# An eleventh buffer slot for expert weights, filled before the attention layer's projection weights

### Which function is being tuned?

```python
for l in range(2):                                   # first_block
    h = rmsnorm(x, g[0])
    y = even_mixer(h, ...) if l % 2 == 0 else odd_mixer(h, ...)
    x = x + rmsnorm(y, g[1])
    x = x + rmsnorm(square(relu(rmsnorm(x, g[2]) @ w1[l])) @ w2[l], g[3])
# second_block
z = modulate(rms_norm(x, g_norm1), sh1, sc1) @ w_in          # 10 blocks of 512 columns
merged = gate_a * (moba_attention(q, k, v) @ w_pa) + gate_b * (short_gated_conv(xb, bg, cg) @ w_pb)
x = x + ga1 * (merged @ w_o)
h2 = modulate(rms_norm(x, g_norm2), sh2, sc2)
# per token: one group of 8 experts, two experts in it; each expert e of 32:
#   (silu(xb @ w1[e]) * (xb @ w3[e])) @ w2[e]        w1, w3: 1024 x 512, w2: 512 x 1024
x = x + ga2 * hierarchical_moe(h2, ...)
```

### What was edited?

There is an eleventh slot, a tile of 16 KB in each partition. Its memory comes from GpSimd's descriptor ring, which is set to 1024. Expert block 0 goes there, and SyncE issues its load behind the last load of the second MLP and ahead of the third block's projection weights, with no wait. The nine events that let blocks 0 to 9 go now let blocks 1 to 10 go. From block 11 on a load waits for the group of block j - 11. Some semaphores are merged in pairs, with the same order of waits (two of these merges are shown; the other two, of the gate rows and of the router's rows, have the same form).

```diff
-MOE_SLOTS = (6, 7, 3, 1, 9, 5, 4, 2, 0, 8)
+MOE_SLOTS = (10, 6, 7, 3, 1, 9, 5, 4, 2, 0, 8)
 NSLOT = len(MOE_SLOTS)
...
         AR = sb("arena", P, AR_END)
+        W10 = sb("early_weights", P, BW)
...
+            if s == WSLOTS + 6:
+                return W10[:, :]
...
             mlp_loads(1, B_MLP1)
+            expert_load(0)
             for b in range(8):
                 load(B_IN2_AT[b], n_type(A["w_in_2"][0], b * NB))
...
             sp.wait_ge(sem("block_used"), B_PB + 1)
-            expert_load(0)
             expert_load(1)
+            expert_load(2)
             sp.wait_ge(sem("block_used"), B_IN2_AT[9] + 1)
-            expert_load(2)
             expert_load(3)
+            expert_load(4)
             sp.wait_ge(sem("part_sum"), len(SEVEN))
-            expert_load(4)
+            expert_load(5)
             sp.wait_ge(sem("merged"), 2)
-            expert_load(5)
+            expert_load(6)
             sp.wait_ge(sem("mg_T"), 3)
-            expert_load(6)
+            expert_load(7)
             for c in range(2):
                 sp.wait_ge(sem("block_used"), B_WO + c + 1)
-                expert_load(7 + c)
+                expert_load(8 + c)
             sp.wait_ge(sem("h2_raw"), 4)
-            expert_load(9)
+            expert_load(10)
             round_loads(NSLOT, 0)
...
-            last.then_inc(sem("acol_raw"), 1)
+            last.then_inc(sem("ml_rows_raw"), 1)
...
-            last.then_inc(sem("mrow_raw"), 1)
+            last.then_inc(sem("ml_rows_raw"), 1)
...
-    nc = bacc.Bacc("TRN2", target_bir_lowering=False, num_devices=1)
+    nc = bacc.Bacc("TRN2", target_bir_lowering=False, num_devices=1, dynamic_dma_scratch_size=1024)
```

More of the change, by code:

```diff
@@ L1370, in _ @@
             act.wait_ge(sem("gates_raw"), 1)
-            act.wait_ge(sem("gate_b"), 1)
+            act.wait_ge(sem("gate_dve"), 1)
             a(GR[:, 0, :], PS[0:4, 7, 0:T], ACT.Tanh, bias=G4[:, 2:3], scale=1.0 / GCAP).then_inc(sem("g_tanh"), 1)
@@ L1387, in _ @@
             finish(B_OD_IN + 2, 2 * NB)
-            act.wait_ge(sem("g_m"), 1)
+            act.wait_ge(sem("gate_dve"), 2)
             a(GR[:, 6, :], GR[:, 5, :], ACT.Exp, scale=-1.0).then_inc(sem("gates_done"), 1)
@@ L1486, in _ @@
                   PS[:, 6 + half, :].rearrange("t (p k) -> t p k", k=KT), ACT.Copy).then_inc(sem("h2_rows"), 1)
-            act.wait_ge(sem("r_shift"), 1)
+            act.wait_ge(sem("r_rows"), 1)
             a(ST[:, 80:88], ST[:, 72:80], ACT.Exp).then_inc(sem("r_exp"), 1)
-            act.wait_ge(sem("r_diff"), 1)
+            act.wait_ge(sem("r_rows"), 2)
             a(ST[:, 98:100], ST[:, 96:98], ACT.Exp).then_inc(sem("r_exp"), 1)
@@ L1854, in _ @@
             dve.wait_ge(sem("gate_in"), 48)
-            tell(v.tensor_scalar(G4[:, 2:4], G4[:, 0:2], 1.0 / GCAP, None, ALU.mult), "gate_b", 1)
+            tell(v.tensor_scalar(G4[:, 2:4], G4[:, 0:2], 1.0 / GCAP, None, ALU.mult), "gate_dve", 1)
             link(v.memset(CRv[:, :, 0:3], 0.0))
@@ L1865, in _ @@
             link(v.tensor_tensor_scan(GR[:, 4, :], GR[:, 3, :], GR[:, 3, :], 0.0, ALU.max, ALU.max))
-            tell(v.tensor_tensor(GR[:, 5, :], GR[:, 1, :], GR[:, 4, :], ALU.add), "g_m", 1)
+            tell(v.tensor_tensor(GR[:, 5, :], GR[:, 1, :], GR[:, 4, :], ALU.add), "gate_dve", 2)
             col_sums(B_OD_IN + 3)
@@ L1883, in _ @@
             part_sums(B_OD_IN + 3, 3 * NB)
-            dve.wait_ge(sem("acol_raw"), 1)
+            dve.wait_ge(sem("ml_rows_raw"), 1)
             link(v.tensor_copy(ST[:, 112:128], PS[:, 4, 0:16]))
-            dve.wait_ge(sem("mrow_raw"), 1)
+            dve.wait_ge(sem("ml_rows_raw"), 2)
             for h in range(4):
@@ L2064, in _ @@
             tell(v.tensor_tensor(ST[:, 72:80].rearrange("p (t g) -> p t g", t=TT), gl, colb(ST[:, 64:66], NG),
-                                 ALU.subtract), "r_shift", 1)
+                                 ALU.subtract), "r_rows", 1)
             sel = st(64, TT, EG, NG)
@@ L2075, in _ @@
             first_max(le, EG, ST[:, 68:70], h2)
-            tell(v.tensor_tensor(ST[:, 96:98], ST[:, 68:70], ST[:, 66:68], ALU.subtract), "r_diff", 1)
+            tell(v.tensor_tensor(ST[:, 96:98], ST[:, 68:70], ST[:, 66:68], ALU.subtract), "r_rows", 2)
             link(v.tensor_tensor(st(384, TT, EG), h1, h2, ALU.add))
```

### Where does the old version spend its time?

One profiled execution on the slowest core, in us unless ns is written; L12 is line 12 of the kernel. 1 busy time (PEld: TensorE's weight loads), 2 busy tenths in 40 slices (PEclk: granted clock), 3 DMA queues, 4 the chain that ended last, 5 costly groups with the idle time before them and its releaser, 6 DMA issues.

```text
span 1499.3 us, 13537 instructions
## 1 busy us (share of the span) xinstructions
PE 1280.9 (85%) x5779; PEld 787.5 (53%) x5779; DVE 552.3 (37%) x718; ACT 216.0 (14%) x371; POOL 84.2 (6%) x77
## 2 busy tenths in 40 slices
PE   8999999999999999999999989999755645646646
PEld 5856747885446754888445778655312212212212
DVE  6488412555344732255435484414100101001001
ACT  2411311110011411111002124113100000000000
POOL 0048100000010001000001200000000000000000
PEclk9999999999999999999999999999968868878878
DMA  9533335884443333686543433477799999999997
GB/s 346 173 112 113 112 134 207 313 300 168 168 169 112 112 124 129 225 291 241 186 180 112 161 120 113 164 329 292 306 427 429 427 428 427 429 428 428 428 426 265
DMA packets 93614, 376.84 MB, mean 251 GB/s; under 512 B 6992, under 2 KB 7664, under 8 KB 81648
## 3 DMA queue, kind: packets, MB, share of 16 engines
q1 hardware_dynamic: 92960, 373.84, 64.3%
q0 software_dynamic: 576, 2.10, 0.4%
q10 hardware_dynamic: 16, 0.00, 0.0%
HBM read 374.88 MB, written 1.05 MB: 251 GB/s over the span
## 4 chain that ended last, share of the span: by engine, by line
PE 67%; DMA 21%; DVE 5%; ACT 2%; SPq 1%; issue 1%; POOL 1%; DVEq 0%; POOLq 0%; ACTq 0%
PE PS L880 15%; PE PS L890 13%; PE PS L679 11%; PE PS L721 8%; DMA weights<-in_w 8%; PE PS L662 7%; PE PS L1114 5%; DMA proj_rows<-in_w 5%; DMA arena<-in_w 4%; DMA normalised<-in_w 4%; PE PS L1150 2%; PE PS L622 1%; SPq L484 1%; PE PS L849 1%; POOL stats L541 1%
## 5 line engine op out<-in xcount | busy, mean ns | idle before, releaser
L880 PE MATMUL PS<-normalised,weights 128*128 128x256 f32 x1024 | 221.5, 379 | 2.6 <-DVE normalised L1560 2.6
L880 PEld LDWEIGHTS PS<-normalised,weights 128*128 128x128 f32 x1024 | 194.4, 190 | 29.4 <-DVE normalised L1560 3.1
L1114 PE MATMUL PS<-weights,x_rows 128*32 128x512 f32 x400 | 142.3, 718 | 68.6 <-DMA proj_rows<-in_w 35.7
L890 PE MATMUL PS<-weights,arena 128*128 128x512 f32 x384 | 167.4, 592 | 0.0
L1114 PE MATMUL PS<-arena,x_rows 128*32 128x512 f32 x304 | 114.9, 718 | 58.8 <-DMA weights<-in_w 57.9
L679 PE MATMUL PS<-weights,normalised 128*128 128x256 f32 x696 | 155.2, 380 | 2.9 <-DVE weights L1610 2.1
L679 PEld LDWEIGHTS PS<-weights,normalised 128*128 128x128 f32 x696 | 131.2, 190 | 24.7 <-issue 6.1
L721 PE MATMUL PS<-weights,arena 128*128 128x512 f32 x288 | 125.1, 593 | 5.0 <-issue 4.1
L662 PE MATMUL PS<-weights,normalised 128*128 128x512 f32 x288 | 125.4, 593 | 1.0 <-ACT normalised L1301 0.8
L890 PEld LDWEIGHTS PS<-weights,arena 128*128 128x128 f32 x384 | 73.0, 190 | 91.0 <-issue 90.9
L2126 DVE TENSOR_TENSOR x_rows<-x_rows,PS 128x512 f32<-128x512 f32 x8 | 8.4, 1046 | 298.3 <-PE PS L1114 298.3
(11 more groups left out here) (328 smaller groups left out, 1433.4 us busy)
## 6 DMA issues: line engine op xcount, KB each, us to landing
weights<-in_w SPq DMA_DIRECT2D x36, 2048.0 KB, 29.9
weights<-in_mlp_w SPq DMA_DIRECT2D x32, 2048.0 KB, 7.7
arena<-in_w SPq DMA_DIRECT2D x29, 2048.0 KB, 30.1
proj_rows<-in_w SPq DMA_DIRECT2D x18, 2048.0 KB, 30.1
proj_rows<-in_w_ada SPq DMA_DIRECT2D x12, 2048.0 KB, 7.9
weights<-in_ev_w_in SPq DMA_DIRECT2D x10, 2048.0 KB, 9.0
weights<-in_w_in SPq DMA_DIRECT2D x10, 2048.0 KB, 7.9
normalised<-in_w SPq DMA_DIRECT2D x9, 2048.0 KB, 32.5
```

Of the source, the lines that this page charges most:

```text
L880: last = mm(PS[:, 4 + 2 * h + j // 2, (j % 2) * T:(j % 2 + 1) * T], wn(s)[:, k, j * P:(j + 1) * P], HT[:, k, :], start=(k == 0), stop=(k = ...
L890: last = mm(PS[:, bank, :], lhs[:, k0 + i, rows], rhs[:, i, :], start=(g == 0 and i == 0), stop=(g == NGRP - 1 and i == 1))
L1114: last = mm(PS[CAP * x:CAP * (x + 1), 4 + kind, :], XG[:, k, CAP * x:CAP * (x + 1)], w[:, k, :], start=(k == 0), stop=(k == KT - 1), tile_ ...
```

### How long did it take before?

| | |
|---|---|
| median of 3 runs | 1502.88 us (1502.25 to 1502.93) |
| the profiled execution | 1501.08 us, span 1499.3 us |
| TensorE, busy | 1280.9 us, 85% of the span |
| VectorE / ScalarE / GpSimd, busy | 552.3 / 216.0 / 84.2 us |
| HBM read | 374.88 MB, 251 GB/s over the span |
| chain that ended last | PE 67%, DMA 21%, DVE 5%, ACT 2%, SPq 1% |
| GpSimd's four transfers `proj_rows<-in_norm_g`, 512 KB each | 4.9 us median to landing |

### What was expected?

The prediction took the kernel to be bound by expert-weight transfers at 428 GB/s from 1058.56 us to about 1487 us. Its sum was 1502.9 - 4.9 - 0.4 = 1497.6 us, with a range of 1496.2 to 1499.2 us.

### What happened to the run time?

The edit hardly moved the run time (-0.35%).

| | before | after |
|---|---|---|
| median, 7 runs each | 1501.40 us (1500.09 to 1502.93) | 1496.52 us (1495.06 to 1498.45) |
| ratio to before, 95% interval | | 0.9965 [0.9955, 0.9975] |
| the profiled execution | 1501.08 us, span 1499.3 us | 1495.06 us, span 1493.3 us |

The change makes the kernel faster by 4.9 us (1501.40 - 1496.52). That is 0.33% of the median before; the ratio in the table, which has the interval, puts it at 0.35%. The base moved too: the three runs shown ahead of the prediction had a median of 1502.88 us, the seven have 1501.40 us.

A forecast was written before the change was run, and what follows sets the result against it.

The forecast's parts named there:

- One block less in the stream: Expert stage, from 1058.56 us to about 1487 us: 85 blocks left, not 86, with the start unchanged; 4.9 us won.
- The early transfer costs nothing: At about 800 us, DMA share 0.48: the moved transfer lands well ahead of the need for the projection weights, no cost.
- 0.4 us more in the tail: Last quad: the third first half no longer waits for the quad's first kind; 0.4 us of a 1.5 us loss won.
- The small ring as a danger: Rival: GpSimd waits within its four transfers, delaying norm powers some 2 us each; about 1506 us; chance of slower 0.05.
- The level: Starting time of the forecast's sum: 1502.9 us, from which 4.9 and 0.4 us were taken.

### Why was the prediction right in its main term and wrong in a small one?

**The main cause.** In the expert stage the kernel is bound by its transfers, and the time is the start of that stage's stream plus the blocks that aren't on the chip by then. The stream starts when TensorE has used the first four expert blocks, at about 1059 us. Until then the DMA engines stand still, with every slot full: their share is 0.00 from 1050 to 1058 us before and after. The change adds an eleventh buffer slot. One more slot lets one more block of 2.097 MB in ahead of that point, and at 428 GB/s a block is 4.90 us. From that start to the last quad's first product it took 392.50 us with nine slots; 387.62, 387.42 and 387.83 us in three kernels with ten; and 382.72, 382.77 and 382.81 us in three with eleven. The measured times follow: ratio 1.0035 with nine slots, 0.9965 with eleven.

**One block less in the stream, 4.9 us: right.** The prediction held the stream's start fixed and took 86 blocks down to 85 at 4.9 us each; the stretch shrank by 4.90 us and the median by 4.88 us. The start stood at 1058.96 us after 1058.56 us.

**The early transfer costs nothing: right, but its place isn't where the gain comes from.** The prediction spoke of the transfer moving to about 800 us. It was issued at 769.25 us, while TensorE was busy without a break. With eleven slots and block 0 loaded only at 984.86 us the kernel took 1497.10 us, ratio 0.9968 [0.9958, 0.9979], like the change; with block 0 loaded early but only ten slots it took 1500.84 us, ratio 1.0001. There was room behind the attention layer as well: the DMA share of 1020 to 1040 us went from 0.74 to 1.00 with the late load.

**0.4 us more in the tail: wrong. This is the step that failed.** The last four blocks come as halves, and with eleven slots the third of the first halves doesn't wait any more for the last quad's first kind. The prediction took it that this earlier issue would fill a loss of the 25 us from 1450 to 1475 us, where 403 GB/s were moved and not 428, and counted 0.4 us for it. The loss isn't a gap that an earlier issue can fill: the row that it was read from has a DMA share of 1.02, so the engines were busy there before the change, and after it the same window shows 1.02 at 395 GB/s. What the runs show in its place is nothing won. The last half block landed 40.79 us after the last quad's first product before (at 1486.97 us) and 40.75 us after it with the change (at 1482.43 us), 0.04 us and not 0.4. With the change but the third half waiting for that kind again, it was issued at 1450.81 us and not at 1438.45 us, and the last half landed 40.77 us after the first product (at 1482.69 us).

TensorE wouldn't have let much more through. Before, it waited 0.49 us for the last half, and after the change not at all, as its own path from the second kind on took 21.4 us (9.31 us of products, 3.63 us of scatter, 3.69 us of the first half's products and the links between them), against 21.2 us before with that wait in it. So the time from the last quad's first product to the last half's product went from 40.83 to 41.05 us, and was 40.99 us with the wait put back: no gain. That TensorE's own path was longer after the change isn't explained here.

**The small ring as a danger: it didn't come.** The prediction's rival was that GpSimd would wait within its four transfers for want of descriptor space and hold up the norms behind them. With the smaller ring, the merged semaphores and the unused tile alone the kernel took 1502.28 us, ratio 1.0006 [0.9997, 1.0015], and GpSimd's four transfers landed in 4.7 us (4.9 us before). In the Trainium skill, SBUF — State Buffer, section "SBUF size: 192, 224, or 256?", counts 16 KiB of each partition as taken away for the descriptors of GpSimd's transfers. Here the kernel's four transfers of 512 KB run with that ring set to 1024, and the slot of 16 KB then finds room beside the other tiles. That there was no room for it with the ring of before wasn't tried.

**The level.** The sum started from 1502.88 us, the median of three runs, and gave 1497.6 us. Seven runs of before have 1501.40 us and 29 later ones 1501.62 us. The measured 1496.52 us thus lies near the lower edge of the range of 1496.2 to 1499.2 us: of the 1.1 us between forecast and time, the base accounts for 1.5 us and the missing tail term for 0.4 us the other way. That two errors partly cancel is luck: the closeness of the total says nothing for the tail term.

**The rate.** The Trainium skill's DMA: Bandwidth & Descriptors, section "Where 436 GB/s comes from", derives a ceiling of 435 GB/s from 16 ports. The 427 to 429 GB/s of every full slice here lie just below it. The same section says that for transfers from HBM the HBM side binds, at about 358 GB/s. This core, the only one that ran, moved more, and the measurement decides. With a DMA share of 1.01 the engines had no idle time to fill, so the change could win only by fewer blocks in the stream.

### What carries over to other kernels?

Where a stage is bound by weights that stream in and its stream waits for a first use, count the blocks that are on the chip at that first use. Each further buffer that can be full by then is worth the transfer of one block, as long as the DMA engines stand still before it, and it matters little when in the slack it is filled. Here that holds for the tenth and the eleventh slot, at 4.9 us each; more slots weren't tried. Look for memory that is set aside and hardly used, such as a descriptor ring for four transfers. Ahead of crediting a tail with a gain, check whether the DMA engines are idle in it at all (a low rate at a share above 1 is no gap), and whether another engine's chain ends within half a microsecond of the transfers.

### What was not expected of the hardware?

The last eight transfers, in half rows of 2 KB, move less than the whole blocks though the engines are as busy. A window of the kernel after:

```profile
1470.00:1475.00 5.00, 4.90 (x22) 2.15 (x14) 1.10 (x2) 0.28 (x1) 0.00 (x0) 1.00 1.05 387
```

It shows 387 GB/s at a share of 1.05, where whole blocks have 428 at 1.01. Before the change the same window had 383 GB/s at 1.04, so this lower rate is what the prediction took for a gap. No run loads the last blocks whole, so that the short rows are the cause isn't shown.

The granted clock of TensorE falls for short times at places that aren't the same in every execution. Before, 1045 to 1050 us had a mean of 0.66 (between the levels of 1.2 and 2.4 GHz), and the 32 products that gather the first quad's tokens (L1078) took 5.44 us; after, that stretch had 1.00 and the same products (L1082) took 3.81 us. The time from the load behind `h2_raw` to the start of the stream is 18.87 us in the three profiled executions in which these products took 5.44 us (the kernel before, eleven slots with block 0 loaded late, and the smaller ring without the slot; equal to 0.01 us) and 17.25 us in the two in which they took 3.81 us (the change, and the change with the tail's wait put back; equal to 0.01 us). The difference of 1.6 us is that of the products themselves, 5.44 - 3.81 = 1.63 us. So the start of the stream moves with the clock by a third of the effect studied here. It may well be part of the spread of some 3 us among runs of one kernel, but with one profiled execution of each kernel that isn't shown. Why the clock falls in one place or another wasn't looked into.

The time from the last half's product to the end of the span is 12.29 us before, 10.57 us after, and between 10.34 and 11.89 us in the experiments. The 1.7 us between the first two make the profiled spans differ by 6.0 us where the medians differ by 4.9 us, and they don't belong to the change.
